# Linear mixing with its decays on a chain of their own, narrower GpSimd splits, retention remainders on VectorE

### Which function is being tuned?

```
# gla_chunked, chunks of 64 tokens, 4 heads, both directions
b = cumsum(log_a); b_last = b[:, :, -1:]
q_dec = q * exp(b); k_inv = k * exp(-b); k_end = k * exp(b_last - b)
att = tril(q_dec @ k_inv.T);  u = k_end.T @ v;  s = decay * s + u
o = att @ v + q_dec @ s_prev
# neighborhood_attention: 8 heads, window 8 x 16 of the grid + all context keys, one softmax
# retention_direction, 4 heads:
scores = (q @ k.T) * decay;  o = scores @ v      # then normalised per head, times silu(g)
# conv_branch: y = silu(layer_norm(depthwise_conv(a * sigmoid(gate)))) @ w_pw
```

### What does the change do?

It has four parts. (1) `main_gla` computes the values of heads 1 to 3 ahead of the second pair's k and q, heads 2 and 3 in `sbk` banks; the transposes of values (`gla_values`) are put two yields into a later projection. The gates, scans and decays leave `side_gla` for a chain of their own, `side_decays`; the second pair's start only once the first pair's scores are planned and 16 pages and 2 banks are free. `side_gla` gets more pauses. (2) `w_split` makes a block's low part in four GpSimd operations of 128x256 instead of two of 128x512. (3) The low halves of `rk`, `rq` and `rv` in the retention go from GpSimd to VectorE, 16 a layer. (4) The sums of squares of the convolution's norm and of the retention's norm are taken 8 and 7 yields later instead of 4 and 3. The numbers of lines grow by 11 behind `side_decays`.

```
--- before.py
+++ after.py
@@ -572,23 +572,25 @@
         evict(("vgc_f", 0), ("oc", "wv_g", 0), 256, sbk)
         evict(("kgc", 0), ("oc", "wk_g", 0), 256, sbk)
         yield
-        for m in range(2):
-            if m:
-                yield from proj("wk_g", m, H, HC)
-            rope_gla(("kg", m), ("o", "wk_g", m))
-            if m:
-                evict(("kgc", m), ("oc", "wk_g", m), 256)
-                yield from proj("wq_g", m, H)
-            rope_gla(("qg", m), ("o", "wq_g", m))
-            for h in (2 * m, 2 * m + 1):
-                if h:
-                    yield from proj("wv_g", h, H, HC)
-                    evict(("vg_f", h), ("o", "wv_g", h))
-                    evict(("vgc_f", h), ("oc", "wv_g", h), 256)
-                if h % 2:
-                    gla_values(h - 1)
+        rope_gla(("kg", 0), ("o", "wk_g", 0))
+        rope_gla(("qg", 0), ("o", "wq_g", 0))
+        for h in range(1, 4):
+            bks = mb if h == 1 else sbk
+            for i, _ in enumerate(proj("wv_g", h, H, HC, bks=bks)):
+                if i == 2 and h > 1:
+                    for x in ((0, 1) if h == 2 else (2,)):
+                        gla_values(x)
+                yield
+            evict(("vg_f", h), ("o", "wv_g", h), 512, bks)
+            evict(("vgc_f", h), ("oc", "wv_g", h), 256, bks)
+        for i, _ in enumerate(proj("wk_g", 1, H, HC)):
+            if i == 2:
+                gla_values(3)
             yield
-            gla_values(2 * m + 1)
+        rope_gla(("kg", 1), ("o", "wk_g", 1))
+        evict(("kgc", 1), ("oc", "wk_g", 1), 256)
+        yield from proj("wq_g", 1, H)
+        rope_gla(("qg", 1), ("o", "wq_g", 1))
 
     def gla_values(h):
         to_tokens(("vg", h), ("vg_f", h), ALL4, mb, ("vg_f", h))
@@ -605,11 +607,13 @@
         pages.give(("ropeq", dst), dst)
         made.add(dst)
 
-    def side_gla():
+    def side_decays():
         yield from p.ready("z")
         for m in range(2):
             if m:
-                yield from p.ready(("kg", m))
+                yield from p.ready(("kg", m), ("qg", m), ("scored", 0))
+                yield from p.room(16)
+                yield from p.free_banks(sbk, 2)
             for b, x, done in (("zb", "la", "lad"), ("zcb", "lac", "lacd")):
                 for dr in range(2):
                     sbk.take((b, (m, dr)))
@@ -637,14 +641,20 @@
                 else:
                     pages.give(("P", g), ("tB", g), ("dec", g))
                 pages.give(("PC", g), ("aw", g))
+                made.add(("decays", g))
                 yield from pause(3)
             pages.give(("kg", m), ("ke", (m, 1)))
             pages.give(("qg", m), ("ke", (m, 1)))
             pages.give(("kgc", m), ("kw", (m, 1)))
-            yield from p.ready(("vg", 2 * m + 1))
+        pages.give(("z",), ("zb", (1, 1)))
+        pages.give(("zc",), ("zcb", (1, 1)))
+
+    def side_gla():
+        for m in range(2):
+            yield from p.ready(("vg", 2 * m + 1), ("decays", (m, 1)))
             for dr in range(2):
                 g = (m, dr)
-                yield from pause(0 if dr else 3)
+                yield from pause(2 if dr else 5)
                 to_tokens(("KT", g), ("KE", g), ALL4, sbk, ("ke", g))
                 pages.give(("KE", g), ("tb", ("KT", g)))
                 to_tokens(("WT", g), ("lac", g), ALL2, sbk, ("kw", g))
@@ -656,7 +666,7 @@
                 step("gla_state0", m, dr)
                 pages.give(("WT", g), ("s0", g))
                 sbk.give(("s0", g), ("S0", g))
-                yield
+                yield from pause(2)
                 sbk.take(("ub", g, 0))
                 sbk.take(("ub", g, 1))
                 step("gla_states", m, dr)
@@ -673,6 +684,8 @@
                 for h in pair:
                     sbk.give(("ab", h, dr), ("am", h, dr))
                 yield
+            made.add(("scored", m))
+            yield from pause(1)
             for h in pair:
                 sbk.take(("ob", h))
                 pages.take(("og_raw", h))
@@ -690,8 +703,6 @@
                 pages.give(("la", g) if dr else ("P", g), ("ob", m))
                 pages.give(("S", g, 0), ("ob", m))
                 pages.give(("S", g, 1), ("ob", m))
-        pages.give(("z",), ("zb", (1, 1)))
-        pages.give(("zc",), ("zcb", (1, 1)))
         sqs = {}
         for i in range(6):
             if i < 4:
@@ -913,7 +924,7 @@
 
     weave(chain(main_gla(), main_og(), main_na(), free_context(), main_gates1(),
                 branch_one("o_gla", "w_branch_gla", "w_mb", None)),
-          [chain(side_gla(), side_na()), side_na_norm(), side_mod()], 1)
+          [side_decays(), chain(side_gla(), side_na()), side_na_norm(), side_mod()], 1)
 
 
 
@@ -1232,7 +1243,7 @@
             sq = Squares(p, ("conv", l))
             for m in range(4):
                 sq.add(("conv", l, m), 0, ("cc", l, m))
-            yield from pause(4)
+            yield from pause(8)
             r = yield from sq.rstd_steps(512, "ones", sbk)
             yield
             for m in range(4):
@@ -1282,7 +1293,7 @@
             for h in range(4):
                 yield from p.ready(("rg", l, h, 1))
                 yield from p.room(14)
-                qk = [p.halves((nm, l, h), (nm, l, h), (nm, l, h), "pool") for nm in ("rk", "rq")]
+                qk = [p.halves((nm, l, h), (nm, l, h), (nm, l, h), "vector") for nm in ("rk", "rq")]
                 yield from pause(6)
                 for j in range(4):
                     sbk.take(("rs", l, h, j))
@@ -1294,7 +1305,7 @@
                         yield
                 p.drop(qk, ("rs", l, h, 3))
                 for i in range(2):
-                    p.halves(("rv", l, h, i), ("rv", l, h, i), ("rvc", l, h, i), "pool")
+                    p.halves(("rv", l, h, i), ("rv", l, h, i), ("rvc", l, h, i), "vector")
                 yield from pause(8)
                 if h < 3:
                     ret_decay(h + 1)
@@ -1308,7 +1319,7 @@
                 sq = Squares(p, ("ret", l, h))
                 for i in range(2):
                     sq.add(("rof", l, h, i), 0, ("rof", l, h, i))
-                yield from pause(3)
+                yield from pause(7)
                 r = yield from sq.rstd_steps(256, "ones", sbk)
                 yield
                 yield
@@ -2992,10 +3003,10 @@
                     w.wait_ge(*when("wdone", b - NH))
                 w.wait_ge(*when("wraw", b))
                 w.wait_ge(*when("whi", b))
-                for j in range(0, 8, 4):
-                    e.tensor_tensor(wlo[:, b % NH, j:j + 4, :], wraw[:, b % NR, j:j + 4, :],
-                                    bc(whi[:, b % NH, j:j + 4, :]), ALU.subtract).then_inc(
-                        *wlod.up(("wlo", b, j // 4), ("wlo", b)))
+                for j in range(0, 8, 2):
+                    e.tensor_tensor(wlo[:, b % NH, j:j + 2, :], wraw[:, b % NR, j:j + 2, :],
+                                    bc(whi[:, b % NH, j:j + 2, :]), ALU.subtract).then_inc(
+                        *wlod.up(("wlo", b, j // 2), ("wlo", b)))
 
             def halves(x, src, made, lane):
                 if lane != "pool":
```

74 lines of the change are left out of this document (42 added, 32 removed).

### What did one profiled run look like?

The page is one execution under the profiler, slowest core; times in us unless marked ns, Lnnn a source line. Parts: engine busy times, 40 slices in busy tenths (PEclk is TensorE's granted clock), DMA queues, the critical chain, the costliest instruction groups (busy, mean ns, idle before and its releaser), DMA issues.

```text
span 2851.0 us, 35241 instructions
## 1 busy us (share of the span) xinstructions
PE 2786.7 (98%) x13802; PEld 2259.6 (79%) x13802; DVE 1266.2 (44%) x1744; ACT 1159.8 (41%) x1745; POOL 1335.5 (47%) x1000
## 2 busy tenths in 40 slices
PE   7999999999999999999999999999999999999998
PEld 6778778788888777787888888877777788888887
DVE  4777424511113767875215202267678642331123
ACT  4334643432233555554234222255555532442232
POOL 2133234454444573665444444446635654344443
PEclk9999999999999999999999999999999999999999
DMA  7343223333334221222332333332212223233322
GB/s 260 119 144 138 81 83 104 100 116 100 99 97 128 74 67 38 82 81 74 103 119 88 97 96 96 98 104 82 67 45 67 82 89 119 89 104 97 99 93 81
DMA packets 89285, 278.03 MB, mean 98 GB/s; under 512 B 9953, under 2 KB 10273, under 8 KB 89121
## 3 DMA queue, kind: packets, MB, share of 16 engines
q1 hardware_dynamic: 89120, 275.78, 29.9%
HBM read 268.40 MB, written 7.34 MB: 97 GB/s over the span
## 4 chain that ended last, share of the span: by engine, by line
PE 84%; DVE 10%; ACT 3%; issue 1%; POOL 1%; DMA 0%; SPq 0%; DVEq 0%; ACTq 0%; POOLq 0%
PE bank L1702 22%; PE bank L1704 22%; PE bank L1703 22%; PE bank L1835 2%; PE bank L1728 2%; PE bank L1720 2%; PE bank L1721 2%; PE bank L1978 1%; DVE pageF L2846 1%; PE bank L1752 1%; PE bank L1753 1%; PE bank L1751 1%; PE bank L1990 1%; POOL pageR L3006 1%; PE bank L1965 1%
## 5 line engine op out<-in xcount | busy, mean ns | idle before, releaser
L2996 POOL TENSOR_TENSOR wlo<-wraw,whi 128x512 fp32r<-128x512 f32 x858 | 1136.3, 1347 | 1285.8 <-ACT whi L2066 1273.3
L1702 PE MATMUL bank<-pageR,whi 128*128 128x512 f32 x3184 | 1271.1, 399 | 6.7 <-ACT pageF L2319 1.9
L1704 PE MATMUL bank<-pageR,wlo 128*128 128x512 f32 x3184 | 1229.1, 386 | 0.0
L1703 PE MATMUL bank<-pageR,whi 128*128 128x512 f32 x3184 | 1228.3, 386 | 0.0
L1702 PEld LDWEIGHTS bank<-pageR,whi 128*128 128x128 f32 x3184 | 598.6, 188 | 151.7 <-issue 31.5
L1703 PEld LDWEIGHTS bank<-pageR,whi 128*128 128x128 f32 x3184 | 599.1, 188 | 129.2 <-issue 15.1
L1704 PEld LDWEIGHTS bank<-pageR,wlo 128*128 128x128 f32 x3184 | 598.2, 188 | 122.3
L2066 ACT ACTIVATE whi<-wraw 128x1024 fp32r<-128x1024 f32 x429 | 450.1, 1053 | 377.6 <-PE bank L1704 280.9
L2140 ACT ACTIVATE pageR<-pageF 128x512 fp32r<-128x512 f32 x200 | 123.8, 629 | 495.0 <-DVE pageF L2705 189.0
L3006 POOL TENSOR_TENSOR pageR<-pageF,pageR 128x512 fp32r<-128x512 f32 x78 | 115.7, 1500 | 164.7 <-ACT pageR L2140 127.7
L2846 DVE SCALAR_TENSOR_TENSOR pageF<-pageF,prm 128x497 f32<-128x497 f32 (+9 forms) x180 | 182.5, 1014 | 2.6
(11 more groups left out here) (245 smaller groups left out, 2609.9 us busy)
## 6 DMA issues: line engine op xcount, KB each, us to landing
wraw<-in_wst SPq DMA_DIRECT2D x429, 512.0 KB, 3.5
pageF<-in_wmod SPq DMA_DIRECT2D x96, 256.0 KB, 4.9
pageF<-in_xT SPq DMA_DIRECT2D x16, 256.0 KB, 4.2
pageF<-in_bias SPq DMA_DIRECT2D x16, 256.0 KB, 4.0
kept<-pageF SPq DMA_DIRECT2D x16, 256.0 KB, 4.9
pageF<-kept SPq DMA_DIRECT2D x16, 256.0 KB, 4.0
out_x<-pageF SPq DMA_DIRECT2D x8, 256.0 KB, 2.0
pageF<-in_cT SPq DMA_DIRECT2D x4, 256.0 KB, 10.0
```

The source lines that it names most:

```text
L1702: e.matmul(o, hi, xh, start=first, stop=False)
L1703: e.matmul(o, hi, xl, start=False, stop=False)
L1704: i = e.matmul(o, lo, xh, start=False, stop=last)
L2996: e.tensor_tensor(wlo[:, b % NH, j:j + 4, :], wraw[:, b % NR, j:j + 4, :], bc(whi[:, b % NH, j:j + 4, :]), ALU.subtract).then_inc(*wlod.up ...
```

### How long did it take before?

| | |
|---|---|
| median of three runs | 2854.76 us |
| profiled execution | 2853.15 us, of which span 2851.0 us |
| granted TensorE clock, mean | 0.997 |
| TensorE busy | 2786.7 us (98%) |
| GpSimd busy | 1335.5 us (47%) |
| VectorE busy | 1266.2 us (44%) |
| ScalarE busy | 1159.8 us (41%) |
| DMA | 278.03 MB, mean 98 GB/s |

### What did the forecast say?

The prediction took TensorE's waits as the bound and summed -12.8 + 0.5 + 2.4 - 7.1 + 1.4 = -15.6 us, forecasting 2838 us, with 2833 to 2843 as its own range and 2829 to 2850 overall.

### What happened to the run time?

The kernel now needs 0.57% less time.

The changed kernel takes 2837.95 us (median of four runs, 2835.89 to 2840.01) against 2854.73 us (four runs beside them): ratio 0.9943, 95% interval 0.9931 to 0.9956, 16.8 us less. The forecast was 2838. The profiled execution took 2835.89 us with a span of 2833.9; mean granted clock 0.997, as before.

The account below looks back on a forecast made before the run.

Parts of the forecast that it names:

- TensorE's waits as the bound: Whole program: TensorE busy 2786.7 of 2851.0 us, so only 64 us can be given back without taking matmuls away.
- Linear attention, -12.8 + 0.5 + 2.4 = -9.9: First block: 12.8 us won from waits and half clock, 0.5 lost at second decays, 2.4 at the attention's tail.
- one of its own signs of being right: First block: no TensorE wait above 2 us between 60 and 170 us.
- Together 10.3 + 2.5 = 12.8 us: First block's linear attention: 10.3 us of TensorE waits go, and the half clock's end gives back 2.5.
- The bare tail, +2.4: End of the grid attention, no projection left to mix in: 1.6 plus 0.8 us lost, bounds 0.3 and 6.0.
- The 1.6 for exponentials: Grid attention's tail: 1.6 us lost, taken as half the latent attention's tail waits for ScalarE exponentials.
- new group of waits of 1 to 4 us: Sign of being right: new TensorE waits, 1 to 4 us in all, just ahead of the `w_branch_na` product.
- Retention, -6.4, and sums, -0.7: Second block's two layers: waits for GpSimd's low halves (4.6 + 1.8 us) and a convolution sum (0.7) go.
- VectorE's collisions as a rival at 0.15: Retention: moved halves are late on VectorE too, so 6.4 us stay, 2844.5 us; chance 0.15.
- I cost them at nothing else: Later sums of squares: 0.7 us won, no other cost, since their results are needed several projections away.
- The split, +1.4 and nothing for collisions: Weight splits: two low-part waits grow about 0.7 us each, 1.4 lost; VectorE's shorter collisions 0, bounds -2 and +2.
- GpSimd as the bound, the slower rival: Feed-forward parts: four operations fill a block's 5.44 us from 1.36 each; at 1.45, about 2905 us; chance 0.05.

Follow-up runs that it names:

- e2: The kernel before with only the split changed, four GpSimd operations of 128x256 a block instead of two: 2848.54 us, ratio 0.9980.
- e5: The kernel before with only the retention's low halves on VectorE and the later sums of squares: 2850.65 us, ratio 0.9988.
- e8: The changed kernel with one GpSimd operation of 128x1024 a block instead of four of 128x256: 2877.24 us, ratio 1.0080.
- e7: The changed kernel with the second pair's decays no longer held until the first pair's scores are planned: 2847.03 us, ratio 0.9976.
- e10: The changed kernel with eight GpSimd operations of 128x128 a block instead of four of 128x256: 2833.00 us, ratio 0.9927.

### Why was the prediction right, and where it was not?

**TensorE's waits as the bound**: right. The span fell by 17.1 us; TensorE's matmuls stayed.

**Linear attention, -12.8 + 0.5 + 2.4 = -9.9**: the step that failed. Every wait it named went, and the half clock at 83 us too. But one of its own signs of being right did not come: there is a wait above 2 us between 60 and 170 us, the one of 3.16. "Together 10.3 + 2.5 = 12.8 us" took these as gains with one thing late next, priced at 0.5. The forecast named what comes into the chain ("two activations of the output gate and two more of the modulation's multiplies"), but did not ask what stands *behind* the chain on VectorE: the multiply that frees a bank, 3.2 us and a stretch at 0.71. Nor did it see the eviction on ScalarE that is late further on (3.4 us). Measured: waits 4.7 us fewer, the clock 0.7 us worse, 5.7 us in the ledger with 1.1 us of start in it; and 1.1 to 2.4 us beside the other parts, since e2 shortens the old waits too.

**The bare tail, +2.4**: 0.8 for the low half behind the row sums came to the tenth (L3017 above). The 1.6 for exponentials did not: the tail's matmuls run without a gap. The analogy with the latent attention's tail was wrong, and of the "new group of waits of 1 to 4 us" only that 0.8 came.

**Retention, -6.4, and sums, -0.7**: the right mechanism in the whole, for a reason that the forecast did not have. It weighed VectorE's collisions as a rival at 0.15 and dismissed them by a slack of 1 to 2 us. With operations of 1024 columns that rival is what happens (16.4 us), with 512 a part of it (1.9 us in e5); at 256 there is none. So the split, another term of the same sum, is what made this one true: without it the ledger has 2.4 + 1.6 us (e5). And "I cost them at nothing else" was wrong for the later sums: alone they lose 12.7 us. The ledger of the whole change has 4.8 + 3.9 = 8.7 us instead of 7.1. Some of the surplus is that a gap costs more than its listed idle: before, matmuls of 0.39 us follow at 0.227 us, but

```profile
1149.72 0.39 PE L1704 MATMUL bank<-pageR,wlo 128*128 128x512 f32 x1
1151.00 0.47 PE L2035 MATMUL bank<-pageR 128*128 128x512 f32 x1 [0.88 <-POOL pageR L3006]
1151.30 0.40 PE L2036 MATMUL bank<-pageR 128*128 128x512 f32 x1
```

from 1149.72 to 1151.30 two distances take 1.58 us instead of 0.45, 1.13 lost where 0.88 is listed; at 1180.34 it is 1.24 for 1.00 by the same count. In the first layer's convolution and retention the listed waits fall from 4.1 us in five gaps to 0.8 in one: 3.3 and four times 0.24 are 4.3 of the 4.8 us; the rest is open.

**The split, +1.4 and nothing for collisions**: the second step that failed. The operation's time was right, the sign of the term wrong. "It shows only where TensorE waits for a low part now, twice, 1.5 us in all" took the rows at their word, but these were waits for a ScalarE eviction behind VectorE, as e8 shows; they went where the forecast has them grow. And the value taken for VectorE's collisions, 0 in a range of -2 to +2, was far off: 6.1 us less alone, 11.6 less on top of e5. GpSimd as the bound, the slower rival, was never near: at 508 ns for 128 columns even eight operations fit.

So 15.6 was forecast and 16.8 measured (17.1 between the profiled executions) by luck. By the ledger the first block's part gave 4.2 us less than forecast, the split at the layers' starts about 3.6 more (2.2 won in place of 1.4 lost), retention and sums 1.6 more, and 0.4 came where nothing was forecast.

### What carries over to other kernels?

When a chain is moved on an in-order engine, list what stands behind it there until the chain's end, and above all what frees a bank or a buffer; here, in the changed kernel as in e7, the longest new waits for VectorE came there, not in the chain. A part that helps only beside another can't be priced alone: time each part alone and the whole without it. Where a wait is put down to one of several semaphores, ask whether that step needs the work named, and look for another run that names something else. And the length of one operation on an engine that has time to spare is worth a look of its own when another engine collides with it.

### What did the hardware show that I had not expected?

- GpSimd's two-input operation took 2440, 1353, 796 and 508 ns at 1024, 512, 256 and 128 columns (means over the whole run). Eight short ones cost 1.7 times the busy time of one long (4.1 against 2.4 us a block), and the kernel is 44 us faster with them.
- A VectorE copy of 64x512 took 1458, 906 and 628 ns at the median beside GpSimd operations of 512, 256 and 128 columns (before, e2, e10), and 418 ns at the least (e8).
- A gap of about 1 us on TensorE cost 0.24 us beyond the idle time that the profile lists, in the two places counted.
- A table load on ScalarE took 1.28 us, twice one of its activations of 512 columns, in a chain where I had counted activations alone; two came.
